# A kernel of two network blocks: retention's key slabs and first value slab as seven block products, and two modulation slabs summed on VectorE

### Which function is being tuned?

```python
def rotary(t, pos):
    half = t.shape[-1] // 2
    ...
    return jnp.concatenate([t1 * cos - t2 * sin, t1 * sin + t2 * cos], axis=-1).astype(t.dtype)

def retention_mixer(h, pos, w_in, w_out):          # w_in: 1024 x 6144
    bsz, L, _ = h.shape
    proj = h @ w_in
    q, k, v, g = jnp.split(proj, [RET_QK, 2 * RET_QK, 2 * RET_QK + RET_V], axis=-1)   # 1024, 1024, 2048, 2048 columns
    q = rotary(q.reshape(bsz, L, RET_HEADS, RET_DK), pos)
    k = rotary(k.reshape(bsz, L, RET_HEADS, RET_DK), pos) * (RET_DK ** -0.5)
    v = v.reshape(bsz, L, RET_HEADS, RET_DV)
    o = retention_chunkwise(q.astype(jnp.float32), k.astype(jnp.float32), v.astype(jnp.float32))
    ...
    return (jax.nn.silu(g) * o) @ w_out

def second_block(...):
    cond = jax.nn.silu(c)
    for i in range(DEPTH_2):
        mod = cond @ ada_w[i] + ada_b[i]           # one vector times 1024 x 6144
        sh1, sc1, g1, sh2, sc2, g2 = jnp.split(mod[:, None, :], 6, axis=-1)
        h = rms_norm_2(x) * (1.0 + sc1) + sh1
        ...                                        # i = 0: y = retention_mixer(h, ...)
        x = x + g1 * y
        h = rms_norm_2(x) * (1.0 + sc2) + sh2
        x = x + g2 * conv_ffn(h, ...)
```

### What does the change do?

The two key slabs and the first value slab go through the seven-product code. GpSimd makes their weight sums and VectorE their token sums (in memory that values will fill later) after the second query head; the keys are rotated from sums in PSUM, one head of a slab before its last product is added and one after. VectorE's sums for the modulation slabs of that stretch are spread anew: one, which ran beside the first value slab, is cut in halves over the key slabs. Modulation slabs 32 and 33 are summed by VectorE, one ahead of the adding of the first two output slabs to `x` and one behind it, and TensorE folds both with one short call before the norm.

```diff
@@ -169,7 +169,8 @@
-SUMMED = MOD_KEYS[4:12] + MOD_KEYS[26:32]
+SUMMED = MOD_KEYS[4:12] + MOD_KEYS[26:34]
+SUMMED_2 = 14
@@ -315,13 +316,10 @@
-        slab(("rk", s), 2)
+        seven([("rk", s)])
...
-        if s:
-            seven([("rv", s)])
-        else:
-            slab(("rv", 0), 2)
+        seven([("rv", s)])
@@ -644,19 +642,22 @@
-                        for kind, a in (("rv", flat(rstd)), ("rg", flat(rstd)), (("up", 0), flat(rstd)), (("up", 1), spare),
+                        for kind, a in (("rk", flat(rstd)), ("rv", flat(rstd)), ("rg", flat(rstd)), (("up", 0), flat(rstd)), (("up", 1), spare),
...
-        value_sums = {s: [flat(rg[:, n:n + 4, :]) for n in ((8, 12, 12) if s == 2 else (0, 4, 4))] for s in range(1, 4)}
+        row_sums = [[flat(rg[:, n:n + 4, :]) for n in at] for at in ((8, 12, 12), (0, 4, 4))]
+        early_tokens = [rv[:, t, at:at + BANK].rearrange("p (k t) -> p k t", t=P)
+                        for t in range(TT) for at in (2 * BANK, 3 * BANK)]
+        turned_key = psum[:, 5, :]
...
-            return partial_sums[key[0] if key[0] in ("rv", "rg") else key[:2]]
+            return partial_sums[key[0] if key[0] in ("rk", "rv", "rg") else key[:2]]
@@ -666,7 +667,15 @@
-            return with_sums(slab(("rv", s)), value_sums[s])
+            return with_sums(slab(("rv", s)), row_sums[s % 2])
+
+        def key_weights(s):
+
+            return with_sums(slab(("rk", s)), row_sums[s])
+
+        def key_out(i):
+
+            return two(psum[:, 6 + i, :])
@@ -1337,16 +1346,17 @@
-                                           start=(s == 0 and k < 4), stop=(last and k >= 4))
+                                           start=k < 4 and (s == 0 or key == MOD_KEYS[34] and q >= 2),
+                                           stop=(last and k >= 4))
...
-            def summed_rows(group, n0, n1):
+            def summed_rows(group, n0, n1, more=False):
...
-                                     summed_in(n0 + n), start=(n < 4), stop=(n + 4 >= n1 - n0)
+                                     summed_in(n0 + n), start=(n < 4), stop=(n + 4 >= n1 - n0 and not more)
@@ -1791,14 +1801,15 @@
             features(("rq", 1), lambda k: h2[:, k, :], 2)
+            pe.wait_ge(ret_tokens, 4)
             for s in range(2):
-                features(("rk", s), lambda k: h2[:, k, :], 2)
-            arrived(("rv", 0))
-            tokens(("rv", 0), lambda k, t: h2[:, k, t * P:t * P + P], TT, BANK)
-            pe.wait_ge(ret_tokens, 4)
-            for s in range(1, 4):
+                arrived(("rk", s))
+                seven_products(("rk", s), key_weights(s), gate_blocks(early_tokens))
+            for s in range(4):
                 arrived(("rv", s))
-                seven_by_tokens(("rv", s), value_weights(s), gate_blocks())
+                if s == 2:
+                    pe.wait_ge(ret_tokens, 8)
+                seven_by_tokens(("rv", s), value_weights(s), gate_blocks(early_tokens if s < 2 else gate_tokens))
             for s in range(4):
@@ -1821,7 +1832,7 @@
-                    summed_rows(7, SUMMED_1, len(SUMMED))
+                    summed_rows(7, SUMMED_1, SUMMED_2)
@@ -1913,7 +1924,7 @@
-                    modulation_rows(MOD_KEYS[32])
+                    summed_rows(8, SUMMED_2, len(SUMMED), more=True)
@@ -1922,7 +1933,7 @@
-                    for key in MOD_KEYS[33:]:
+                    for key in MOD_KEYS[34:]:
@@ -2330,21 +2341,16 @@
+            for s in range(2):
+                copy_first(("rk", s), 2)
...
-                if s:
-                    copy_first(("rv", s), 2)
+                copy_first(("rv", s), 2)
...
-                    key, n = (("rv", s), t), 2 * s + t
+                    n = 2 * s + t
...
-                    if s:
-                        for p in ((5, 3) if t else (2, 4)):
-                            copied(act, (("rv", s), p))
-                        own.link(nc.scalar.activation(v_of_head, v_of_head, ACT.Copy, accum_out=v_mean[:, n:n + 1]))
-                    else:
-                        read_ready(act, key)
-                        read_done(nc.scalar.activation(v_of_head, bank(key), ACT.Copy, accum_out=v_mean[:, n:n + 1]),
-                                  key)
-                        copied(act, key)
+                    for p in ((5, 3) if t else (2, 4)):
+                        copied(act, (("rv", s), p))
+                    own.link(nc.scalar.activation(v_of_head, v_of_head, ACT.Copy, accum_out=v_mean[:, n:n + 1]))
@@ -3162,27 +3168,6 @@
-            for n, (name, dst) in enumerate((("rq", rq), ("rk", rk))):
-                for h in range(RET_HEADS):
-                    key = ((name, h // 2), h % 2)
-                    read_ready(dve, key)
-                    a, b = two(rot[:, 0, :]), two(rot[:, 1, :])
-                    own.mark(V.tensor_tensor(a, two(bank(key)), over_tiles(cos2, 2), ALU.mult))
-                    read_done(V.tensor_tensor(b, two(bank(key)), over_tiles(sin2, 2), ALU.mult), key)
-                    dve.wait_ge(dve_step, own.n)
-                    copied(dve, key)
-                    own.mark(V.tensor_tensor(dst[:, 2 * h, :], a[:, 0, :], b[:, 1, :], ALU.subtract))
-                    V.tensor_tensor(dst[:, 2 * h + 1, :], a[:, 1, :], b[:, 0, :], ALU.add).then_inc(ret_qk, 1)
-                    dve.wait_ge(dve_step, own.n)
-                    dve.wait_ge(ret_qk, 4 * n + h + 1)
-                    if n == 0 and h == 0:
-                        state_angles()
-                    if n == 0 and h == 1:
-                        modulation(6)
-                    if n == 0 and h == 3:
-                        state_factors()
-
-
@@ -3219,17 +3204,72 @@
-            b = gate_blocks()
-            for n, (out, x0, x1) in enumerate((("T1", "B12", "B11"), ("T3", "B22", "B12"), ("T2", "B22", "T1"),
-                                               ("T4", "B21", "T2"))):
-                if n > 1:
-                    dve.wait_ge(ret_tokens, n if n == 3 else 1)
-                V.tensor_tensor(b[out], b[x0], b[x1], ALU.subtract).then_inc(ret_tokens, 1)
-
-            sum_of_rows(8)
-            sum_of_rows(9)
+            def sums_of_tokens(tokens, done):
+
+                b = gate_blocks(tokens)
+                for n, (out, x0, x1) in enumerate((("T1", "B12", "B11"), ("T3", "B22", "B12"), ("T2", "B22", "T1"),
+                                                   ("T4", "B21", "T2"))):
+                    if n > 1:
+                        dve.wait_ge(ret_tokens, done + (n if n == 3 else 1))
+                    V.tensor_tensor(b[out], b[x0], b[x1], ALU.subtract).then_inc(ret_tokens, 1)
+
+            for h in range(RET_HEADS):
+                key = (("rq", h // 2), h % 2)
+                read_ready(dve, key)
+                a, b = two(rot[:, 0, :]), two(rot[:, 1, :])
+                own.mark(V.tensor_tensor(a, two(bank(key)), over_tiles(cos2, 2), ALU.mult))
+                read_done(V.tensor_tensor(b, two(bank(key)), over_tiles(sin2, 2), ALU.mult), key)
+                dve.wait_ge(dve_step, own.n)
+                copied(dve, key)
+                own.mark(V.tensor_tensor(rq[:, 2 * h, :], a[:, 0, :], b[:, 1, :], ALU.subtract))
+                V.tensor_tensor(rq[:, 2 * h + 1, :], a[:, 1, :], b[:, 0, :], ALU.add).then_inc(ret_qk, 1)
+                dve.wait_ge(dve_step, own.n)
+                dve.wait_ge(ret_qk, h + 1)
+                if h == 0:
+                    state_angles()
+                if h == 1:
+                    modulation(6)
+                    copied(dve, ("cols", 6))
+                    sums_of_tokens(early_tokens, 0)
+                if h == 2:
+                    state_factors()
+
+            def turn_key(h, done):
+
+                a, b, src = two(rot[:, 0, :]), two(turned_key), key_out(h % 2)
+                own.mark(V.tensor_tensor(a, src, over_tiles(cos2, 2), ALU.mult))
+                own.link(V.tensor_tensor(b, src, over_tiles(sin2, 2), ALU.mult))
+                own.mark(V.tensor_tensor(rk[:, 2 * h, :], a[:, 0, :], b[:, 1, :], ALU.subtract))
+                V.tensor_tensor(rk[:, 2 * h + 1, :], a[:, 1, :], b[:, 0, :], ALU.add).then_inc(ret_qk, 1)
+                dve.wait_ge(dve_step, own.n)
+                dve.wait_ge(ret_qk, done)
+
+            first_product, with_sixth, with_seventh, with_fifth = partial_sums["rk"]
+            for s in range(2):
+                key = ("rk", s)
+                with_sixth_product(key, 2)
+                read_done(with_seventh_and_fifth(key, 2, key_out(1)[:, :, P:T]), (key, 5))
+                sum_of_rows(8, 4 * s, 4 * s + 4)
+                read_done(plus_product(key, 2, 2, first_product, key_out(0)[:, :, 0:P]), (key, 2))
+                read_done(plus_product(key, 4, 2, with_seventh, key_out(1)[:, :, 0:P]), (key, 4))
+                for p in (5, 4):
+                    copied(dve, (key, p))
+                turn_key(2 * s + 1, RET_HEADS + 2 * s + 1)
```

(29 more changed lines are left out.)

### What did one profiled run look like?

How to read it: one execution, slowest core, us unless ns; L and a number is a source line. 1 busy time by engine, 2 the same in 40 slices (tenths; PEclk the granted TensorE clock), 3 DMA queues, 4 the chain that set the end, 5 groups by cost and what they waited for, 6 DMA issues and landing times. The chain is left out here.

```text
span 2035.6 us, 27661 instructions
## 1 busy us (share of the span) xinstructions
PE 1927.5 (95%) x11116; PEld 1260.8 (62%) x11116; DVE 774.2 (38%) x1661; ACT 394.5 (19%) x771; POOL 409.8 (20%) x354
## 2 busy tenths in 40 slices
PE   7999999999898899988999999999999999999998
PEld 5644644443343333333443357998898888989998
DVE  3767432223122221212222145863534315452563
ACT  3125221111111111111111030221103206320221
POOL 0000000000000000000000001401794951337764
PEclk9999999999999999999999999999999999899999
DMA  9987699999999999999999995963624343334432
GB/s 374 378 297 263 234 392 406 425 423 427 428 429 428 429 429 428 428 429 429 429 429 428 423 393 199 330 233 133 210 69 155 124 173 107 125 130 172 165 120 78
DMA packets 120094, 615.60 MB, mean 302 GB/s; under 512 B 5344, under 2 KB 9568, under 8 KB 90560
## 3 DMA queue, kind: packets, MB, share of 16 engines
q1 hardware_dynamic: 118240, 604.43, 74.3%
q0 software_dynamic: 1760, 9.83, 1.3%
HBM read 613.20 MB, written 1.05 MB: 302 GB/s over the span
## 5 line engine op out<-in xcount | busy, mean ns | idle before, releaser
L1657 PE MATMUL psum<-ring,arena 128*64 128x512 f32 (+1 forms) x3200 | 687.6, 603 | 64.1 <-DMA ring<-in_w_in_dram 62.3
L1657 PEld LDWEIGHTS psum<-ring,arena 128*64 128x64 f32 (+1 forms) x3200 | 222.9, 135 | 502.4 <-issue 433.0
L1234 PE MATMUL psum<-arena,ring 128*128 128x256 f32 (+1 forms) x1440 | 326.9, 389 | 1.6 <-ACT arena L2127 0.9
L1234 PEld LDWEIGHTS psum<-arena,ring 128*128 128x128 f32 x1440 | 272.3, 190 | 53.9 <-issue 16.6
L2260 ACT ACTIVATE arena<-psum 128x512 f32<-128x512 f32 (+1 forms) x144 | 79.0, 571 | 729.4 <-PE psum L1657 725.4
L3736 POOL DMA_DIRECT2D arena<-in_pos_dram x1 | 0.5, 543 | 907.9 <-PE psum L1786 907.9
L1253 PE MATMUL psum<-arena,ring 128*128 128x128 f32 x1358 | 160.3, 276 | 1.1 <-DVE rstd L3205 0.6
L1253 PEld LDWEIGHTS psum<-arena,ring 128*128 128x128 f32 x1358 | 155.6, 192 | 3.3 <-issue 1.8
L2942 DVE TENSOR_SCALAR arena<-consts,arena 128x64 f32<-128x64 f32 (+2 forms) x64 | 15.7, 310 | 318.7 <-PE psum L1657 318.7
L3718 POOL TENSOR_TENSOR ring<-ring 128x1024 f32<-128x1024 f32 (+1 forms) x46 | 121.8, 2648 | 26.4 <-PE psum L1253 20.5
L2967 DVE TENSOR_TENSOR arena<-psum,arena 128x512 f32<-128x512 f32 x60 | 38.6, 684 | 223.4 <-PE psum L1678 223.4
(11 more groups left out here) (464 smaller groups left out, 2261.1 us busy)
## 6 DMA issues: line engine op xcount, KB each, us to landing
ring<-in_w_in_dram SPq DMA_DIRECT2D x120, 2048.0 KB, 17.1
ring<-in_w_out_dram SPq DMA_DIRECT2D x60, 2048.0 KB, 17.2
ring<-in_w_ada_dram SPq DMA_DIRECT2D x36, 2048.0 KB, 13.6
ring<-in_w_up_dram SPq DMA_DIRECT2D x22, 2048.0 KB, 8.1
ring<-in_w_ret_dram SPq DMA_DIRECT2D x12, 2048.0 KB, 19.1
ring<-in_w_down_dram SPq DMA_DIRECT2D x16, 1408.0 KB, 6.1
ring<-in_w_qkv_dram SPq DMA_DIRECT2D x4, 2048.0 KB, 20.1
ring<-in_w_in_dram SPq DMA_DIRECT2D x8, 1024.0 KB, 17.4
```

Source lines behind the costliest of these rows:

```text
L1234: ins = nc.tensor.matmul(bank(c)[:, at:at + n], w[:, k, m * P:m * P + P], r, start=(k == 0), stop=(k == k_tiles - 1))
L1657: ins = nc.tensor.matmul(psum[at:at + size, p, :], act[:, k, n:n + size], w, start=(k < 3 - halves), stop=(k >= KD - 3 + halves))
```

### How fast was the old version?

| | before |
|---|---|
| time, median of 3 runs | 2036.76 us (2036.74 to 2038.46) |
| profiled execution: time, span | 2037.42 us, 2035.6 us |
| TensorE busy | 1927.5 us, 95% of the span |
| VectorE, ScalarE, GpSimd busy | 774.2, 394.5, 409.8 us |
| mean granted TensorE clock | 0.988 of full speed |
| DMA queue `q1` (the weights) | 604.43 MB, 74.3% of 16 engines' span |

### Did it help?

The edit hardly moved the run time (+0.44%).

The changed kernel takes 2047.44 us (2045.34 to 2050.38, five runs) against 2036.80 us before; the ratio is 1.0044, with a 95% interval of 1.0033 to 1.0054.

The account below looks back on a forecast made before the run. The prediction took TensorE to bound the kernel where the change acts; 4.2 us from the seven-product slabs and 2.2 us from the modulation slabs made 6.4 us off 2036.76, giving 2030.4 us, range 2029.0 to 2032.8.

Parts of the forecast that it names:

- VectorE and GpSimd take the new sums: Key and value slabs: both engines, busy about two slabs of 26 us, absorb the added sums while TensorE never stops.
- The products' own saving: Two key slabs and first value slab: seven products instead of a plain slab save 1.25 us twice and 1.7 once, 4.2 us.
- The rival: Three slabs: VectorE's chain through sums and rotations holds PSUM banks, 16 us each, about 2041 us; slower by over 0.2%: 0.03.
- The modulation slabs: Slabs 32 and 33 off TensorE around the norm: 0.7 and 1.76 us saved, some 0.2 lost waiting for token sums; 2.2 us.
- the chain of waits lies on TensorE from the norm into the up projections: Norm into up projections: TensorE carries the chain of waits, so what it saves should reach the end.

### Why was the prediction wrong?

**Main cause.** VectorE's adds with two operands in SBUF stand still while GpSimd runs a weight sum. The change brings GpSimd's sums, 2.4 us each, forward beside the query rotations, some small adds and a second set of token sums, which are such adds: rotations of 0.42 us became 2.57, a 128x32 add of 0.19 became 2.35, token sums of 0.69 became 1.8 to 2.8. VectorE came late to the sums that free PSUM banks, and TensorE waited. With GpSimd's sums cut to 8 of 1024 columns and VectorE's instructions untouched, the two long waits vanished and the time went from 2047.44 to 2036.16 us (1.0044 and 0.9988 of the kernel before). With the work kept whole, but the second token sums copied by ScalarE and two query rotations passed through PSUM, it went to 2034.44 us, 0.9977 of the kernel before (0.9965 to 0.9989).

**The failed step: "VectorE and GpSimd take the new sums", because in the value slabs they were already busy 20.97 and 19.90 of 26 us while TensorE never stopped.** Those durations were carried over to other operands. In the value slabs of the kernel before every VectorE operation reads at most one tensor from SBUF: product sums and running modulation sums have the other in PSUM. The rotations and token sums, with two in SBUF, ran while GpSimd idled: it had waited 60 us for those very token sums. The kernel before did show the price elsewhere, for one in the norm ahead of the first up slab, in its timeline:

```profile
1437.94 2.36 POOL L3718 TENSOR_TENSOR arena<-ring,arena 128x1024 f32<-128x1024 f32 x1
...
1439.45 1.13 DVE L2585 TENSOR_TENSOR rstd<-rstd 128x256 f32<-128x256 f32 x1
```

A multiply of two SBUF operands, with a median of 0.43 us on this line, took 1.13 and ended 0.28 us after GpSimd's sum did. The Trainium skill says as much: the page "SBUF — State Buffer", section "SBUF: two separate sides", states that VectorE and GpSimd share one pair of ports by an exclusive lock, that a VectorE operation with two SBUF inputs needs the pair against a GpSimd operation that reads SBUF, and that whichever starts second waits for the whole instruction of the other. The traces agree: 0.42 became 2.57 us beside a 2.42 us sum, and with one operand in PSUM it stayed at 0.41.

**Where the loss sits.** The stage of the projections, from the modulation columns ahead of the second query slab to those ahead of the output slabs, took 171.77 us instead of 163.47: 8.3 us more instead of 4.2 less, 12.5 us off. The slabs account for 12: 3.0 in the first key slab (15.55 against 12.51), 6.7 in the first value slab (18.80 against 12.09), 0.4 and 1.9 in the second and third value slab. Of these 12 the standstill, with what followed from it, makes 10.5: with GpSimd's sums cut short, key and value slabs together fell from 85.4 to 74.9 us. The other 1.6 us stayed in the third value slab, where VectorE was late for a reason that was not tested. Of the 6.7 in the first value slab, 1.8 came on top of the wait: behind it TensorE's granted clock was 0.50, and one product took 3.49 us instead of 1.73.

**The products' own saving, forecast 4.2 us: right in size.** A plain slab of 13.8 us was to become 12.53 for keys and 12.0 for values (these figures add up to 4.3). An undisturbed key slab took 12.51 us and a value slab 12.09. With the ScalarE copies and the rotations through PSUM, key and value slabs together fell from 77.7 to 74.3 us, 3.4 less; the 0.9 that is missing is the third value slab, which took 13.0 us instead of 12.1.

**The rival.** The forecast named VectorE holding PSUM banks as the strongest way to end slower, at 2041 us, and gave slower 0.03. It took the danger for one of the amount of work. The amount fits, with the third value slab left open: in the kernel with copies and PSUM rotations VectorE is busy 20.89 of 25.0 us in the key slabs, and TensorE never stops there. What did not fit was two engines that can't run these operations side by side.

**The modulation slabs, forecast 2.2 us: the saving on TensorE held, the wait behind it was mis-sized.** From the modulation columns ahead of the output slabs to those behind the first up slab it took 1.4 us less in the changed kernel (78.55 against 79.93), and 1.7 less with this half of the change alone, whose whole time was 0.9989 of before, with an interval of 0.9978 to 1.0001. The first up product did start 2.3 us earlier, counted from the end of the output slabs (8.35 against 10.65 us), but it and the next one then took 0.9 us more, waiting for normed tiles and token sums; 0.2 was forecast for that. The forecast held that the chain of waits lies on TensorE from the norm into the up projections; with two modulation slabs fewer it lay on VectorE and ScalarE for 10 us of that way. The standstill is in it too: the multiply in the norm that took 1.13 us before now started earlier under the same GpSimd sum and took 1.79. What this alone cost was not tested.

### What carries over to other kernels?

Before work is moved onto VectorE beside GpSimd, look for each operation's operands, not only its length: here, with two tensors in SBUF, its duration beside a GpSimd sum was its own plus up to one GpSimd instruction, even for an add of 0.19 us. Busy shares of two engines that overlapped well were no guide to operations with other operand places, and a busy share counts standing still as work. Where it bit, one operand kept in PSUM, or a copy on an idle ScalarE, took the cost away here at no extra time on the critical path.

### What did the runs show of the hardware?

- In the key and value slabs the standstill is lopsided: VectorE's adds lost up to 2.2 us each behind sums of 2.4 us, while GpSimd's sums grew only from 2.36 to at most 2.80 us between them.
- It goes the other way where GpSimd's operation is the short one and comes second. In the first up slab of the kernel before, a GpSimd multiply of 0.62 us took 1.60 beside a VectorE sum of two SBUF operands, and ended 0.49 us after it:

```profile
1457.65 1.55 DVE L3195 TENSOR_TENSOR ring<-ring 128x1024 f32<-128x1024 f32 x1
...
1458.09 1.60 POOL L3776 TENSOR_TENSOR arena<-arena,tiny 128x256 f32<-128x256 f32 x1
```

- After TensorE had idled for 4.8 us at full clock, the granted clock was 0.50 (1.2 of 2.4 GHz) for the next 3.4 us and 1.00 behind that; the wait of 2.1 us in the first key slab left it at 1.00.
